# Value weights loaded ahead of query weights, the own block's values made ahead of the queries, and smaller first loads in a hybrid decoder step on eight cores

### What does this kernel compute?

```python
def even_projections(x, w_in, b_f):
    h = x @ w_in
    ...
    u, g, q, k, v, f = jnp.split(h, cuts, axis=-1)
    a = u * jax.nn.sigmoid(g)          # into the 31 taps of the convolution
    ...                                # q, k, v: 8 heads of 64
    logf = jax.nn.log_sigmoid(f + b_f)
```

### What was edited?

The first token load and the first weight load are cut smaller (`X_PARTS`, `FIRST_TILES`). The loads of the value weights are issued ahead of the two ring loads that hold the query weights. TensorE makes the own block's value tile ahead of the query groups and waits for six emptied banks before it. ScalarE and VectorE interleave the split of the value weights with the sigmoids and the products of u and g, and VectorE places its convolution taps otherwise.

```diff
+X_PARTS = ((0, 1), (1, 2), (2, 4), (4, KT))
+FIRST_TILES = 2
...
             def tokens_in(n):
-                sp.dma_start(XOWN[:, 2 * n:2 * n + 2, :], t["x_own"][:, 2 * n:2 * n + 2, :]).then_inc(x_in[n], 16)
+                lo, hi = X_PARTS[n]
+                sp.dma_start(XOWN[:, lo:hi, :], t["x_own"][:, lo:hi, :]).then_inc(x_in[n], 16)
...
             tokens_in(0)
-            first_weights(WIDE, 0, NUG // 2)
-            first_weights(0, NUG // 2, NUG)
+            first_weights(WIDE, 0, FIRST_TILES)
+            first_weights(0, FIRST_TILES, NUG)
             for k in range(1, WIDE):
-                if k % 2:
-                    tokens_in(k // 2 + 1)
+                for n, (lo, _) in enumerate(X_PARTS):
+                    if k == lo:
+                        tokens_in(n)
                 first_weights(k, NUG * k, NUG * (k + 1))
...
+            for n in range(len(WV_PARTS)):
+                values_in(n)
             ring(4)
             ring(5)
-            for n in range(len(WV_PARTS)):
-                values_in(n)
...
-            for i in range(HT):
-                product(G_Q + i, lambda k: XOWN[:, k, HA:NX], N0)
...
             pe.wait_ge(pads_zero, 1)
+            pe.wait_ge(taken, G_UG + 6)
+            first_value_tile()
+            for i in range(HT):
+                product(G_Q + i, lambda k: XOWN[:, k, HA:NX], N0)
             pe.wait_ge(taken, G_UG + 8)
-            first_value_tile()
             value_tile(1)
...
 # ScalarE (gate(i): the sigmoid of before, now a function)
-            for n in range(len(WV_PARTS)):
-                values_high(n)
+            values_high(0)
+            values_high(1)
+            gate(0)
+            values_high(2)
+            gate(1)
+            gate(2)
+            values_high(3)
+            gate(3)
+            value_tile(0)
...
 # VectorE (gated(i): the product of before, now a function)
+            values_low(0)
+            values_low(1)
+            gated(0)
+            values_low(2)
+            gated(1)
+            gated(2)
+            values_low(3)
+            gated(3)
...
-            some_taps(9)
-            queries((0, 1))
-            values_low(0)
-            queries((2,))
-            values_low(1)
-            queries((3,))
-            values_low(2)
-            values_low(3)
+            some_taps(8)
+            forget_gates(0)
+            some_taps(2)
+            queries((0,))
...
+            some_taps(3)
+            queries((3,))
```

More of the change, by code:

```diff
@@ L755, in _ @@
             for k in range(WIDE):
-                pe.wait_ge(x_in[k // 2], 16)
+                for n, (lo, _) in enumerate(X_PARTS):
+                    if k == lo:
+                        pe.wait_ge(x_in[n], 16)
                 pe.wait_ge(w_first[k if k else WIDE], 16)
                 for g in range(NUG):
-                    if k == 0 and g == NUG // 2:
+                    if k == 0 and g == FIRST_TILES:
                         pe.wait_ge(w_first[0], 16)
                     pe.matmul(PS[:, bank(G_UG + g), 0:NX], weight(NUG * k + g), XOWN[:, k, :], start=k == 0, stop=False)
-            pe.wait_ge(x_in[WIDE // 2], 16)
             pe.wait_ge(w_in[RING], 16)
@@ L1119, in _, with gate @@
             act.copy(first_chunk(XH[0], 0, P), OWN_BLOCK).then_inc(xo_hi, 1)
-            for i in range(HT):
+            def gate(i):
                 act.wait_ge(acc_done, G_UG + 2 * i + 1)
@@ L1124, in _, with value_tile @@
                 act.activation(SIG[:, i % 2, :], PS[:, 2 * i, 0:NX], ACT.Sigmoid).then_inc(sig_ready, 1)
-            for n in range(len(WV_PARTS)):
-                values_high(n)
+            def value_tile(v):
+                for j in range(2):
+                    act.wait_ge(v_done, 2 * v + j + 1)
+                    if j == 1:
+                        act.wait_ge(f_step, v + 1)
+                    act.copy(VA[:, TILES[v], 2 * j:2 * (j + 1), :], PS[:, 4 + 2 * (v % 2) + j, 0:256].rearrange("p (c d) -> p c d", c=2)).then_inc(v_taken, 1)
+            values_high(0)
[7 more added lines that the diff above has]
+            value_tile(0)
             act.wait_ge(xa_in, 16)
@@ L1143, in keys_high @@
                     act.copy(WKH[:, k:k + HT, :], WKRAW[:, k:k + HT, :]).then_inc(wk_hi, 1)
[L1145 to L1151, removed]
             def tail_values():
@@ L1172, in keys @@
                         rest(i)
-            value_tile(0)
             keys_high()
@@ L1359, in _, with gated @@
             low(first_chunk(XL[0], 0, P), OWN_BLOCK, first_chunk(XH[0], 0, P)).then_inc(xo_lo, 1)
-            for i in range(HT):
+            def gated(i):
                 dve.wait_ge(acc_done, G_UG + 2 * i + 2)
@@ L1410, in some_taps, with forget_gates @@
                     next(conv, None)
-            some_taps(9)
-            queries((0, 1))
-            values_low(0)
-            queries((2,))
-            values_low(1)
-            queries((3,))
-            values_low(2)
-            values_low(3)
+            def forget_gates(v):
+                dve.wait_ge(v_done, 2 * v + 2)
+                if v == 2:
+                    dve.wait_ge(pads_zero, 2)
+                    dve.tensor_tensor(FZ[0:QUAD, (NSLOT - 1) * NH:], PS[P - QUAD:, 4, P:P + NH], PRM[P - QUAD:, R_BF:R_BF + NH], ALU.add).then_inc(f_step, 1)
+                else:
+                    dve.tensor_tensor(FZ[:, TILES[v] * NH:(TILES[v] + 1) * NH], PS[:, 5 + 2 * (v % 2), 256:256 + NH], PRM[:, R_BF:R_BF + NH], ALU.add).then_inc(f_step, 1)
+            some_taps(8)
+            forget_gates(0)
+            some_taps(2)
+            queries((0,))
             for half, (k, ready, done) in enumerate(((slice(0, HT), xa_hi, xa_lo), (slice(HT, KT), xc_hi, xc_lo))):
@@ L1422, in _ @@
                 low(first_chunk(XL[0], P, FIRST_W)[:, k], XTRAW[:, k], first_chunk(XH[0], P, FIRST_W)[:, k]).then_inc(done, 1)
+                queries((half + 1,))
+            some_taps(3)
+            queries((3,))
             def keys_low():
@@ L1430, in _ @@
             for v in range(NSLOT):
[L1431 to L1436, removed]
+                if v:
+                    forget_gates(v)
                 if v == 0:
-                    some_taps(5)
+                    some_taps(3)
                     keys_low()
```

### What does the profiler show before the change?

One profiled execution on the slowest core, in us unless ns is written; L12 is line 12 of the kernel. 1 busy time (PEld: TensorE's weight loads), 2 busy tenths in 40 slices (PEclk: granted clock), 3 DMA queues, 4 the chain that ended last, 5 costly groups with the idle time before them and its releaser, 6 DMA issues.

```text
span 513.4 us, 10562 instructions; the slowest of 8 cores (511.1 to 513.4 us)
## 1 busy us (share of the span) xinstructions
PE 496.5 (97%) x4340; PEld 481.1 (94%) x4340; DVE 268.5 (52%) x563; ACT 199.1 (39%) x450; POOL 104.8 (20%) x157
## 2 busy tenths in 40 slices
PE   6999999999999999999999999999999999999993
PEld 5999999999767799999999999999999999999992
DVE  0177978553468727999888566395343000000004
ACT  0345431326337835888787654310233000010002
POOL 2009988761300045000000011100120000001110
PEclk9999999999999999999999999999999999999998
DMA  8999130312240646777677657697877887874971
GB/s 219 312 323 271 41 124 2 89 33 73 92 179 3 229 146 228 259 272 268 246 260 265 224 223 260 257 324 285 294 258 284 285 302 269 301 271 167 171 236 43
DMA packets 18864, 107.64 MB, mean 210 GB/s; under 512 B 2828, under 2 KB 4788, under 8 KB 7296
## 3 DMA queue, kind: packets, MB, share of 16 engines
q1 hardware_dynamic: 17568, 103.94, 59.0%
q0 software_dynamic: 1248, 3.03, 2.1%
HBM read 105.49 MB, written 1.43 MB: 208 GB/s over the span
## 4 chain that ended last, share of the span: by engine, by line
PE 83%; DMA 7%; DVE 4%; SPq 2%; issue 1%; ACT 1%; ACTq 0%; DVEq 0%
PE PS L722 33%; PE PS L749 17%; PE PS L750 7%; PE PS L773 6%; PE PS L774 6%; PE PS L775 6%; DMA WVRAW<-in_w_v 4%; DMA RINGW<-in_w_stream 3%; PE PS L974 2%; PE PS L962 2%; DVE MX L1519 1%; PE PS L733 1%; SPq L530 1%; PE PS L801 1%; PE PS L946 1%
## 5 line engine op out<-in xcount | busy, mean ns | idle before, releaser
L1351 DVE TENSOR_TENSOR RINGL<-RINGW,WHI 128x1024 fp32r<-128x1024 f32 x61 | 73.7, 1223 | 16.1 <-ACT WHI L1248 16.1
L749 PE MATMUL PS<-X,WHI 128*128 128x302 f32 x320 | 80.6, 342 | 0.1
L750 PE MATMUL PS<-X,RINGL 128*128 128x152 f32 x320 | 74.9, 234 | 0.0
L722 PE MATMUL PS<-XA,RINGW 128*128 128x136 f32 x640 | 74.4, 278 | 0.0
L722 PEld LDWEIGHTS PS<-XA,RINGW 128*128 128x128 f32 x640 | 74.3, 189 | 0.0
L1248 ACT CAST WHI<-RINGW 128x1024 fp32r<-128x1024 f32 x62 | 63.9, 1046 | 0.3 <-DMA RINGW<-in_w_stream 0.3
L750 PEld LDWEIGHTS PS<-X,RINGL 128*128 128x128 f32 x320 | 61.2, 191 | 0.0
L749 PEld LDWEIGHTS PS<-X,WHI 128*128 128x128 f32 x320 | 60.3, 189 | 0.3 <-DVE X L1645 0.2
L749 PE MATMUL PS<-H,WHI 128*128 128x302 f32 x176 | 44.3, 342 | 0.0
L722 PE MATMUL PS<-HN,RINGW 128*128 128x136 f32 x352 | 41.3, 279 | 0.9 <-DMA RINGW<-in_w_stream 0.9
L722 PEld LDWEIGHTS PS<-HN,RINGW 128*128 128x128 f32 x352 | 41.0, 189 | 1.1 <-DMA RINGW<-in_w_stream 1.1
(11 more groups left out here) (300 smaller groups left out, 1000.0 us busy)
## 6 DMA issues: line engine op xcount, KB each, us to landing
RINGW<-in_w_stream SPq DMA_DIRECT2D x83, 1024.0 KB, 6.2
RINGQ<-in_w_stream SPq DMA_DIRECT2D x3, 1024.0 KB, 16.2
RINGW<-in_w_stream SPq DMA_DIRECT2D x5, 512.0 KB, 9.9
WVRAW<-in_w_v SPq DMA_DIRECT2D x4, 520.0 KB, 19.5
WKRAW<-in_w_k SPq DMA_DIRECT2D x2, 1024.0 KB, 23.0
XCBRAW<-in_x_keys SPq DMA_DIRECT2D x1, 1536.0 KB, 28.8
XCCRAW<-in_x_keys SPq DMA_DIRECT2D x1, 1536.0 KB, 7.6
CST<-in_consts SPq DMA_DIRECT2D x1, 950.0 KB, 25.8
```

The source lines that it names most:

```text
L722: m = pe.matmul(PS[:, bank(g), 0:n], weight(i), x(k), start=k == 0, stop=k == GROUPS[g][1] - 1)
L749: pe.matmul(PS[:, bank(g), 0:2 * n], WHI[:, no % HRING, i % HTL, :], x[:, k, 0:2 * n], start=k == 0, stop=False)
L750: m = pe.matmul(PS[:, bank(g), 0:n + n % 2], low_place(i // PT_)[:, i % PT_, :], x[:, k, 0:n + n % 2], start=False, stop=k == last)
L1351: return dve.tensor_tensor(out, raw, hi.bitcast(F32), ALU.subtract)
```

### How long did it take before?

| what | value |
|---|---|
| device time, median of 3 runs | 514.97 us (513.66, 514.97, 515.26) |
| span of the profiled execution, slowest core | 513.4 us (cores: 511.1 to 513.4) |
| PE busy | 496.5 us, 97% |
| DVE busy | 268.5 us, 52% |
| ACT busy | 199.1 us, 39% |
| POOL busy | 104.8 us, 20% |
| DMA moved | 107.64 MB, mean 210 GB/s |
| core 3, 5.0 to 35.7 us: DMA share | 0.97 to 1.03, at 268 to 315 GB/s |
| core 3, 0 to 42.5 us: PE busy | 36.99 us |
| PE granted clock in the same stretches | 1.00 |

### What was expected?

TensorE without a gap and 16 full DMA engines bound the first 42 us. A 5.2 us idle wait less 0.9 us of removed waits loses 4.3 us: 515.0 + 4.3, about 519.3, taken as 519.0 us, range 515.8 to 521.3.

### Faster or slower?

Slower: a run takes 1.4% more time than it did.

The changed kernel took 522.53 us (median of 4 runs); the kernel before took 515.11 us (4 runs). The ratio is 1.0138, with a 95% interval of 1.0118 to 1.0159: 7 us slower. Some executions, of any kernel here, show the cores of one die at a lower granted clock and take longer (one of the changed kernel's four took 541.47 us), so the ratios are of the undisturbed ones. In the profiled executions all eight cores are slower. Their spans were 511.1 to 513.4 us before and are 515.6 to 520.7 us after. The mean span went from 511.9 to 518.3 us.

What follows compares the result with a forecast made beforehand.

Steps and rivals of the forecast that it cites:

- The value weights come about 7 us sooner, near 26 us: First part of the value weights, before there at 33.0 us, lands about 6.8 us sooner without two ring loads ahead.
- The chain of two casts, subtractions and products: ScalarE and VectorE work ahead of the value tile: products wait until 29.7 us, sixth bank empty near 32.6 us.
- TensorE idles 5.2 us: TensorE, after the gates, waits from 27.4 us until the sixth bank is empty near 32.6 us.
- The smaller first loads start TensorE about half a microsecond sooner: At the kernel's start: a head start of about half a microsecond for TensorE, which vanishes in the wait for banks.
- Taking off 0.9 us of waits that disappear: On TensorE: two short waits of weight loads for the split value weights go away, 0.9 us together.
- the sum: Whole kernel: 515.0 us plus a loss of 4.3 us, about 519.3 us, taken as 519.0 us.
- nothing later would absorb or add anything: Nothing later on TensorE up to 120 us waits, so the shift reaches the end; GpSimd's later convolution has slack.

### Why the forecast of 519.0 us fell short of 522.5 us

The main cause of the measured loss: TensorE runs out of work after the gates (the matmuls of u and g) and waits, 3.9 us in the mean of the cores and 4.6 us in the slowest, until VectorE has emptied six PSUM banks. VectorE and ScalarE are late because two parts of the value weights, which land at 25 to 28 us, are split ahead of the first sigmoid. Behind that idle time TensorE's granted clock is down to 0.50 on seven of eight cores, and the own block's value tile takes 7.4 us in the mean, 7.9 in the slowest core, instead of 5.8. A third, smaller term is that the gates end 0.84 us later. The three make 6.4 of the 6.5 us by which the tail's values, the work behind the queries and the first two value tiles, start later in the mean.

With the sigmoids and products ahead of the split, the kernel's ratio to the one before was 1.0089 instead of 1.0138. With ten extra matmuls in the idle time, six of eight cores kept their clock and did the tile in 5.8 us. What is left without the sigmoids' delay belongs to the order itself, as read from that kernel's trace: the value tile in front of the queries waits 2.1 us for weights whose split the queries used to hide. No run put the queries back in front.

Point by point, against what was forecast:

- The value weights come about 7 us sooner, near 26 us: right. The first cast starts at 25.3 us in the mean, before at about 32.
- The chain of two casts, subtractions and products empties the sixth bank near 32.6 us: right within 0.4 us (32.97 in the mean, 32.2 to 33.9), partly by luck. From the second cast to the value tile the forecast has 5.3 us and the changed kernel took 6.03. The forecast left out the load of the sigmoid's table, 1.28 us, which the new order moves from idle time to behind the second cast; with that load made early the stretch was 5.15 us on five cores. A second cast at 26.9 instead of 27.3 us made up for half of the 0.7 us. The Trainium skill, page "ScalarE: Activation LUTs", section "What ACT_TABLE_LOAD costs", gives about 1283 ns for the load, and the trace agrees with 1.28 us. It adds a drain of about 1380 ns for each switch, with which the trace does not agree: in the slowest core the cast ended at 28.94, the load ran from 28.96 to 30.24, and the sigmoid began at 30.25. The advice of its section "Rules for kernel authors", to do all functions of one set before switching, does not tell the two orders apart: both kernels have twelve table loads, and only the place of one of them changed.
- TensorE idles 5.2 us: the idle time is shorter (3.9), because the gates themselves end at 29.1 and not at 27.4 us. Half of that is that I had read one core, which ended them early (the mean before was 28.2), and half that they end 0.8 us later in the changed kernel. For the sum the later end does not count: from the old mean end of the gates to the start of the value tile are 4.7 us.
- The smaller first loads start TensorE about half a microsecond sooner, and this vanishes in the wait: the start is 1.2 us sooner, but TensorE then waits 2.0 us for loads inside the first stage, before 0.3, so the gates end later and not sooner. That none of it reaches the value tile was right: with the first loads as before, the tile began at 32.96 us instead of 32.97.
- Taking off 0.9 us of waits that disappear: mis-sized. Only core 3, the slowest of the profile before, had such a wait worth the name, 1.1 us in all from its value tile to the tail. The other seven had none, so the mean gains 0.1 us.
- The step that failed: the sum had only waits in it and priced all work at its old duration. That the idle time lowers the clock of the work behind it was missing. It costs 1.65 us in the mean, 2.1 us in the slowest core and 2.7 in the worst. Added to the forecast of 519.0 the 2.1 us make 521.1, and the 0.9 us that were not there to be won make 522.0.
- That nothing later would absorb or add anything, GpSimd's later convolution included: right. From the tail's values to the end are 463.9 us in both kernels.
- The spread: the cores' spans lay within 2.3 us before and within 5.1 us after, as the landing of the loads now decides how long each core idles and whether it loses its clock. The metric takes the slowest.

The Trainium skill, page "TensorE: Matmul & The Clock Gate", section "What's actually happening", says that the array's clock has a half rate and a full rate, chosen by how busy TensorE has been recently. The slowest core of the changed kernel agrees: its granted clock was 1.00, then 0.50 after the idle stretch, then 1.00 again once it had worked. A chip on which four variants of the changed kernel ran also showed a third level, 0.81, from 26 to 34 us on four of its cores, for example.

### What carries over to other kernels?

When a reorder opens an idle stretch on a matrix engine that was busy without a break, price twice: the stretch itself, and the work right behind it at half clock; here 2 us of idle time were already enough on some cores. Filler work helped here only where it came soon: six cores that had idled up to 1.8 us ahead of ten extra matmuls kept their clock, but on the two cores that had idled 2.2 and 3.4 us it fell while these ran. Ahead of an in-order engine's short jobs that free buffers (here a sigmoid of 0.3 us) never put work that waits for a load, unless the load is sure to be there; and when a function moves behind plain copies, look where its table load goes. Read the arrival of loads on all cores before fixing an order by it, since the slowest core counts and the arrival differs by over 1 us between them (24.7 to 26.1 us for the first part of the value weights here). A smaller first load starts an engine sooner, but look whether the loads behind it keep up.

### What did the runs show of the hardware that was not expected?

With equal idle times of 2.1 us, in the changed kernel with its sigmoids and products put ahead of the split of the value weights, five cores lost the full clock and three kept it. The clock can fall after the engine has resumed: in core 4 TensorE had been idle from 28.5 to 30.65 us, and the granted clock was 0.99 from 30.5 to 31.0 us and 0.50 in the next half microsecond, where TensorE was fully busy. With ten extra matmuls ahead of the value tile, core 1 resumed at 32.7 us, and its clock was 1.00 until 33.5.

At the start of the kernel the granted clock is shown as 1.00 but the matmuls run at about half the later pace. Core 3 before, windows of the first stage (length, busy us and instructions of TensorE, of its weight loads, of VectorE, ScalarE and GpSimd, then granted clock, DMA share, GB/s):

```profile
5.00:7.00 2.00, 1.99 (x7) 2.00 (x8) 0.00 (x0) 0.00 (x0) 0.00 (x0) 1.00 0.96 286
...
11.00:13.00 2.00, 2.00 (x15) 2.00 (x14) 0.00 (x0) 0.00 (x0) 0.00 (x0) 1.00 1.03 276
```

Seven instructions in 2 us, then fifteen; the median matmul record is 508 ns in the first window and 317 ns in the second, and no idle time lies between them. What slows them no run here shows. So starting TensorE 1.2 us sooner with less data bought little: in core 6 the changed kernel did 4 instructions in 1.54 us and waited 0.71 us for the next load. For a kernel's first stage read the instructions counted per window beside the column of the granted clock, which did not show this.
